# Layer 0's input weights and tables by converting transfers from GpSimd's queue, with conditioning matmuls in column groups and eight staging slots

### What does this kernel compute?

```python
# x (8, 4096, 1024), c (8, 1024), ctx (8, 256, 1024), c_ctx (1024,)
def adaln(cond, w, b):                       # w (1024, 3072)
    m = silu(cond) @ w + b
    return split(m, 3)                       # shift, scale, gate

for layer in (0, 1):
    shift, scale, gate = adaln(c, ada_w[layer], ada_b[layer])
    shift_c, scale_c, gate_c = adaln(c_ctx, ada_w[layer], ada_b[layer])
    h = rms_norm(x, norm_g[layer]) * (1 + scale) + shift
    if layer == 0:
        u, v, g_a, x_b, g_b = split(h @ w_in_ab)          # five blocks of 512
        v = layer_norm(v, v_g) in chunks of 128 tokens
        y_a = u * (spatial_w @ v + spatial_b) * silu(g_a)
        y_b = real(fft2(x_b over tokens and 128 channels)) * silu(g_b)
        y = concat(y_a, y_b) @ w_out_ab                   # the same for ctx with the _c values
        ctx = ctx + gate_c * y_ctx
    else:
        q, k, v, g = split(h @ w_in_c)                    # window attention with 2-D rotary, sinks
        y = (attention * silu(g)) @ w_out_c               # keys and values of ctx too
    x = x + gate * y
return rms_norm(x, final_g)
```

### What does the change do?

- *Conditioning.* `scdup` has 16 + 16 columns instead of 64 + 64, and matmul k writes PSUM partitions 32 (k % 4) to 32 (k % 4) + 31, so that four partial sums stand in four column groups. The transposes become matmuls with a selector of two columns (`sel2`), which sums the four groups; `bcast` becomes a full matmul with a selector of 128 equal columns (`selx` or `selg`) and a one-row matmul that adds the bias. The bias is no longer added in the copy out of PSUM: it is loaded once as columns (`bT`, a new input) and as rows (`brow`).
- *Slots.* Layer 0's conditioning has 8 slots instead of 4; the first 8 blocks are asked for without a wait, the x tiles before the small tables.
- *Weights.* `win` is filled by five converting transfers of whole blocks from GpSimd's queue, the first after conditioning block 6 has landed, then two in flight. `CASTS` and `win_load` go. The tables come by converting transfers from GpSimd's queue too.
- *Order.* Conditioning blocks 8 to 11 wait only for blocks 0 to 3's matmuls. Layer 1's first block comes later behind its load. `wt` and `wc` are interleaved with three empty entries each. The `xrl` steps stand after the first and second `gb` of m = 7.

```diff
-    scdup0, modg = b.t("scdup", [128, 8, 128]), b.t("modg", [128, D])
+    scdup0, modg = b.t("scdup", [128, 8, 32]), b.t("modg", [128, D])
...
     awst0 = [b.t("awst%d" % i, [128, 8, 256]) for i in range(4)]
+    b = Map(nc, stg_at, 24576)
+    awst0 += [b.t("awst%d" % i, [128, 8, 256]) for i in (4, 5, 6)]
+    b = Map(nc, r2.at + 10240, 8192)
+    awst0 += [b.t("awst7", [128, 8, 256])]
...
-        extra = [("cnorm", 0), ("cnorm", 1), ("tabl", "tabc"), ("tabl", "tabi"), ("tabl", "fc"), ("adal", (0, 9))]
-        extra += [("tab", "tabc"), ("adal", (0, 8)), ("tab", "tabi"), ("adal", (0, 10)), ("tab", "fc"), ("adal", (0, 11))]
+        extra = [("adal", (0, 8)), ("cnorm", 0), ("adal", (0, 9)), ("cnorm", 1), ("tab", "tabc"), ("adal", (0, 10))]
+        extra += [("adal", (0, 11)), ("tab", "tabi"), ("tab", "tabii"), ("tab", "fc")]
...
-        extra += [("adal", (1, 0)), ("adal", (1, 1))]
+        extra += [("adal", (1, 0)), ("adal", (1, 1))] + [("", 0)] * 5
...
         for k in range(8):
-            extra += [("wt", k)] + ([("wlt", k + 2)] if k < 6 else [])
-        for i in range(5):
-            extra += [("wc", i)] + [("", 0)] * 6
+            extra += [("wt", k)] + ([("wlt", k + 2)] if k < 6 else []) + ([("wc", k // 2)] if k < 8 and k % 2 == 0 else []) + [("", 0)] * 3
+            extra += [("wc", 4)] if k == 7 else []
...
                 main += [("v", 4 * m + j), ("gb", (m, j))]
-            if m == 7:
-                main += [("xrl", jc) for jc in range(4)]
+                if m == 7 and j < 2:
+                    main += [("xrl", 2 * j), ("xrl", 2 * j + 1)]
...
-        first, rest = main[:24], main[24:]
-        out = [("norm", t) for t in range(4)] + [("turn", (0, h)) for h in range(4)] + first
+        for i, after in ((3, ("norm", 5)), (4, ("norm", 7))):
+            main.insert(main.index(after) + 1, ("win", i))
+        first, rest = main[:26], main[26:]
+        out = [("norm", t) for t in range(4)] + [("win", i) for i in range(3)] + [("turn", (0, h)) for h in range(4)] + first
...
             for k in range(8):
-                i = e.matmul(out=P.f[z][:, 0:256], lhsT=scd_[l][:, k, :], rhs=st[:, k, :], start=k == 0, stop=k == 7)
+                g = 32 * (k % 4)
+                i = e.matmul(out=P.f[z][g:g + 32, 0:256], lhsT=scd_[l][:, k, :], rhs=st[:, k, :], start=k < 4, stop=k >= 4)
...
-                i = e.transpose(out=P.f[z][:, j * 128:(j + 1) * 128], in_=mod[:, ch * 128:(ch + 1) * 128], identity=identF[:])
+                i = e.matmul(out=P.f[z][:, 2 * j:2 * j + 2], lhsT=mod[:, ch * 128:(ch + 1) * 128], rhs=sel2[:], start=True, stop=True)
...
-            e.matmul(out=P.f[z][:], lhsT=onesF[p0:p0 + 1, :], rhs=mod[p0:p0 + 1, c0:c0 + 512], start=True, stop=True
+            e.matmul(out=P.f[z][:], lhsT=selg[:] if key[0] == "gc" else selx[:], rhs=mod[:, c0:c0 + 512], start=True, stop=False)
+            e.matmul(out=P.f[z][:], lhsT=selx[p0:p0 + 1, :], rhs=row[p0:p0 + 1, b0:b0 + 512], start=False, stop=True
                      ).then_inc(P.full[z], 1)
...
+            elif w == "win":
+                if k == 0:
+                    e.wait_ge(*C.at("aw", (0, 6)))
+                elif k >= 2:
+                    e.wait_ge(*C.at("wl", k - 2))
+                blk = WIN0[k]
+                e.dma_start(out=ap(win, blk * 4096, [[1, 4096]]), in_=d_win0.ap()[:, blk * 4096:(blk + 1) * 4096]
+                            ).then_inc(*C.landed("wl", k, k))
...
+                elif k == 4:
+                    e.wait_ge(*C.at("wot", 7))
...
         for cb in range(4, 8):
-            e.wait_ge(*P.filled(("ada", 0, cb - 4)))
-            ada_load(0, cb, 4)
-        for i in range(4):
-            win_load(i)
+            ada_load(0, cb, 8)
```

More of the change, by code:

```diff
@@ L439, in build @@
     WIN1 = (2, 0, 1, 3, 4)
-    WIN0 = [(blk, kh) for blk in (3, 1, 4, 2, 0) for kh in range(2)]
+    WIN0 = (3, 1, 4, 2, 0)
     def pe(e):
@@ L494, in weights @@
         def weights(blk):
-            for kh in range(2):
-                e.wait_ge(*C.at("wcast" + "ad"[WIN0.index((blk, kh)) % 2], (blk, kh)))
+            e.wait_ge(*C.at("wl", WIN0.index(blk)))
         def turn_pair(key, j_of, xs, ks, nt):
@@ L511, in pe @@
             ada(0, cb)
+        e.wait_ge(*C.at("sel", 0))
         for q in range(4):
@@ L796, in act @@
     def act(e):
-        def cast(blk):
-            i = WIN0.index((blk, 0))
-            e.wait_ge(*C.at("wl", i))
-            e.copy(out=ap(win, blk * 4096, [[1, 2048]]), in_=ap(awst0[i % 4], 0, [[1, 2048]])).then_inc(*C.done("wcasta", (blk, 0)))
         def silu(key, dst, nt):
@@ L809, in act @@
         for w, k in S1:
-            if (w, k) in CASTS:
-                cast(CASTS[w, k][0])
             if w == "norm":
@@ L945, in dve @@
     def dve(e):
-        def cast(blk):
-            i = WIN0.index((blk, 1))
-            e.wait_ge(*C.at("wl", i))
-            e.tensor_copy(out=ap(win, blk * 4096 + 2048, [[1, 2048]]), in_=ap(awst0[i % 4], 0, [[1, 2048]])
-                          ).then_inc(*C.done("wcastd", (blk, 1)))
         def scdup_of(l):
-            e.tensor_copy(out=scd_[l][:, :, 0:64], in_=ap(sc, 0, [[1, 8], [0, 64]]))
-            e.tensor_copy(out=scd_[l][:, :, 64:128], in_=ap(sc, 8, [[1, 8], [0, 64]])).then_inc(*C.done("scdup", l))
+            e.tensor_copy(out=scd_[l][:, :, 0:16], in_=ap(sc, 0, [[1, 8], [0, 16]]))
+            e.tensor_copy(out=scd_[l][:, :, 16:32], in_=ap(sc, 8, [[1, 8], [0, 16]])).then_inc(*C.done("scdup", l))
         def ada(l, cb, dst):
             z, n = P.of(("ada", l, cb))
-            e.wait_ge(*C.at("aw", (l, cb)))
             e.wait_ge(*P.filled(("ada", l, cb)))
-            e.tensor_tensor(out=dst, in0=P.f[z][:, 0:256], in1=adab_[l][cb % len(adab_[l])][:], op=ALU.add).then_inc(P.free[z], 1)
+            e.tensor_copy(out=dst, in_=P.f[z][:, 0:256]).then_inc(P.free[z], 1)
         def modT_of(l, q):
@@ L1006, in dve @@
         e.tensor_copy(out=identB[:], in_=identF[:]).then_inc(*C.done("identB", 0))
+        e.tensor_reduce(out=sel2[:], in_=ap(identF, 0, [[16, 2], [32, 4]]), axis=mybir.AxisListType.X, op=ALU.add).then_inc(*C.done("selr", 0))
+        e.wait_ge(*C.at("selr", 0))
+        e.tensor_copy(out=selx[:], in_=ap(sel2, 0, [[0, 128]]))
+        e.tensor_copy(out=selg[:], in_=ap(sel2, 1, [[0, 128]])).then_inc(*C.done("sel", 0))
         e.wait_ge(*C.at("sc", 0))
@@ L1257, in vrstd @@
             e.tensor_tensor(out=s[:, 9:10], in0=s[:, 8:9], in1=mhalf[:, 0:1], op=ALU.pow).then_inc(*C.done("vrs", tag))
-        e.memset(mhalf[:], -0.5)
-        e.memset(onesF[:], 1.0).then_inc(*C.done("ones", 0))
-        e.wait_ge(*C.at("ones", 0))
+        e.memset(mhalf[:], -0.5).then_inc(*C.done("half", 0))
+        e.wait_ge(*C.at("half", 0))
         for w, k in S1:
@@ L1451, in sp @@
                     e.wait_ge(*P.filled(("ada", 1, cb - 2)))
-                ada_load(l, cb, 4 if l == 0 else 2)
+                ada_load(l, cb, 8 if l == 0 else 2)
+                if l == 1 and cb == 0:
+                    e.dma_start(out=brow1[0:1, :], in_=bass.AP(d_ada_b, 4 * D, [[0, 1], [1, D]])).then_inc(*C.landed("brow", 2, 0))
+                    e.dma_start(out=brow1[64:65, :], in_=bass.AP(d_ada_b, 5 * D, [[0, 1], [1, D]])).then_inc(*C.landed("brow", 3, 0))
+                    e.dma_start(out=bT1[:], in_=d_bT.ap()[1]).then_inc(*C.landed("brow", 4, 0))
             elif w in ("wol", "wlt"):
```

91 lines of the change are left out of this document (34 added, 57 removed).

### What does the profiler show before the change?

One profiled execution on the slowest core, in us unless ns is written; L12 is line 12 of the kernel. 1 busy time (PEld: TensorE's weight loads), 2 busy tenths in 40 slices (PEclk: granted clock), 3 DMA queues, 4 the chain that ended last, 5 costly groups with the idle time before them and its releaser, 6 DMA issues.

```text
span 1410.9 us, 31148 instructions; the slowest of 8 cores (1386.5 to 1410.9 us)
## 1 busy us (share of the span) xinstructions
PE 1288.8 (91%) x9596; PEld 709.8 (50%) x9596; DVE 809.0 (57%) x1643; ACT 665.0 (47%) x1149; POOL 429.0 (30%) x565
## 2 busy tenths in 40 slices
PE   4887999979999796779999999999999999999985
PEld 3633455536664344634555555555555555555543
DVE  0345216642324342736777777777777777777763
ACT  1142113312121213515666666666767666666774
POOL 0014106612123521013334243333333343433321
PEclk9777779989999997989999999999999999999997
DMA  9876214345563578441102120211112021202001
GB/s 270 297 255 206 95 38 143 103 116 174 164 195 100 132 139 220 161 170 46 46 31 77 46 75 33 74 48 46 61 52 71 31 76 46 76 32 76 17 32 46
DMA packets 60334, 145.16 MB, mean 103 GB/s; under 512 B 5648, under 2 KB 38032, under 8 KB 53392
## 3 DMA queue, kind: packets, MB, share of 16 engines
q1 hardware_dynamic: 59456, 137.93, 30.0%
q0 software_dynamic: 720, 5.24, 2.2%
HBM read 114.98 MB, written 33.42 MB: 105 GB/s over the span
## 4 chain that ended last, share of the span: by engine, by line
PE 79%; DMA 8%; issue 3%; DVE 3%; POOL 3%; SPq 2%; ACT 1%; DVEq 0%; POOLq 0%; ACTq 0%
PE p L726 20%; PE p L491 10%; PE p L755 10%; PE p L791 8%; PE p L707 8%; PE p L773 6%; PE p L458 5%; PE p L483 5%; DMA s_adabl<-ada_b 1%; DMA yT_scratch<-s_ya 1%; DMA xb_scratch<-s_xbo 1%; PE p L783 1%; DMA s_adab<-ada_b 1%; PE p L715 1%; PE p L735 1%
## 5 line engine op out<-in xcount | busy, mean ns | idle before, releaser
L921 ACT ACTIVATE s_PT<-p 128x512 bf16<-128x512 f32 x632 | 356.1, 600 | 195.2 <-PE p L755 184.3
L726 PE MATMUL p<-s_winc,s_hTl 128*128 128x512 bf16 x1280 | 296.5, 379 | 0.0
L1358 POOL TENSOR_TENSOR s_og<-s_on,s_sgl 128x256 bf16<-128x256 f32 x128 | 94.0, 735 | 356.8 <-DVE s_on L1230 356.8
L726 PEld LDWEIGHTS p<-s_winc,s_hTl 128*128 128x128 bf16 x1280 | 125.3, 98 | 147.6 <-issue 0.8
L491 PE MATMUL p<-s_hT,s_win 128*128 128x512 bf16 x768 | 189.8, 399 | 6.9 <-ACT s_win L800 6.0
L483 PE MATMUL p<-s_win,s_hT 128*128 128x512 bf16 x512 | 128.5, 405 | 22.5 <-DVE s_vh L1002 14.1
L1214 DVE TENSOR_TENSOR s_PT<-s_PT,s_maskb 128x512 bf16<-128x512 bf16 x248 | 126.0, 518 | 30.5 <-ACT s_PT L921 29.0
L755 PE MATMUL p<-s_qT,s_kTd 128*128 128x512 bf16 x376 | 128.5, 382 | 2.0 <-ACT s_PT L921 0.9
L707 PE MATMUL p<-s_wout,s_yTg 128*128 128x512 bf16 x504 | 122.1, 386 | 8.2 <-DMA s_yTg<-yT_scratch 8.2
L491 PEld LDWEIGHTS p<-s_hT,s_win 128*128 128x128 bf16 x768 | 76.3, 101 | 103.2 <-issue 41.1
L791 PE MATMUL p<-s_wo,s_ogT 128*128 128x512 bf16 x512 | 122.5, 383 | 1.5 <-ACT s_ogT L928 1.5
(11 more groups left out here) (171 smaller groups left out, 1972.5 us busy)
## 6 DMA issues: line engine op xcount, KB each, us to landing
s_xt<-x SPq DMA_DIRECT2D x32, 512.0 KB, 7.2
s_x1t<-x SPq DMA_DIRECT2D x32, 512.0 KB, 3.6
out<-s_x1t SPq DMA_DIRECT2D x32, 512.0 KB, 2.7
s_awst<-ada_w SPq DMA_DIRECT2D x12, 1024.0 KB, 12.5
s_awstl<-ada_w SPq DMA_DIRECT2D x12, 1024.0 KB, 6.1
s_awst<-w_in_ab SPq DMA_DIRECT2D x10, 1024.0 KB, 10.5
s_yTg<-yT_scratch SPq DMA_DIRECT2D x14, 512.0 KB, 4.9
s_winc<-w_in_c POOLq DMA_DIRECT2D x5, 1024.0 KB, 10.6
```

The lines of the kernel that those rows point to most:

```text
L726: i = e.matmul(out=P.f[z][:], lhsT=hT1[k % 2][:, kk, :], rhs=winc[:, blk, kk, :], start=kk == 0, stop=kk == 7)
L921: e.activation(out=pt[:], in_=P.f[z][:], func=AF.Exp, scale=0.125).then_inc(P.free[z], 1)
L1358: e.tensor_tensor(out=og[t % 2][:, kh * 256:(kh + 1) * 256], in0=on_t[kh % 2][:], in1=sg1[t % 3][:, kh * 256:(kh + 1) * 256], op=ALU.mult) ...
```

### How long did it take before?

| | us |
|---|---|
| median of 3 runs | 1413.77 |
| lowest, highest | 1411.69, 1415.47 |
| profiled execution | 1412.41 |
| its span, slowest core (core 0) | 1410.9 |
| spans of the 8 cores | 1386.5 to 1410.9 |
| TensorE busy | 1288.8 (91%) |
| VectorE, ScalarE, GpSimd busy | 809.0, 665.0, 429.0 |
| share of the 16 DMA engines, hardware queue | 30.0% |

### Faster or slower?

Run time went down by 5.1%.

| | before | changed |
|---|---|---|
| first comparison, median us | 1412.73 (4 runs) | 1341.55 (4 runs) |
| ratio, 95% interval | | 0.9491, 0.9449 to 0.9533 |
| again, on another occasion | 1402.03 (11 runs) | 1342.68 (6 runs), ratio 0.9557, 0.952 to 0.9594 |
| a third time | 1402.61 (9 runs) | 1338.15 (5 runs), ratio 0.954, 0.9521 to 0.956 |
| profiled execution | 1412.41 | 1338.15 |

What follows compares the result with a forecast made beforehand. Transfers were taken to bound the kernel up to 100 us, TensorE after it. The terms summed to -54.4 us from 1412.4, giving 1360 after the median adjustment; own range 1345 to 1375, wider range 1338 to 1395.

Steps and rivals of the forecast that it cites:

- part 3: Conditioning matmuls in four column groups: 9 pass times instead of 16 per block, -7.4 us in layer 0, -23 in layer 1.
- Part 1: The front: slots for all eight conditioning blocks and converting weight transfers bring the last weight block forward, -12 us.
- the prediction's own sign: Wrong if the clock behind 205 us is lower, or a new wait over 10 us stands in the first 560 us.
- Part 2: Block row 1: earlier loads and moved table casts halve the 5.9 us wait for the context's turned tile, -3 us.
- Broadcasts +9: Gate row broadcasts: a full matmul and a one-row one replace one one-row matmul, eight times, costing 9 us.
- Layer 1's selectors +3: Layer 1's selector matmuls: 32 weight loads instead of 16, costing 3 us (0 to 6).
- Part 4: Layer 1's conditioning transfers: first block asked for ten steps ahead, waits fall from 10.6 to about 5 us, -6.
- Part 5: Scaling of wo1: GpSimd multiplies spread over two block rows shorten TensorE's wait for the centred v, -10 us.
- Part 6: Turn to the Fourier stage: XR transfers moved before the last three gate stores, -5 us (0 to -8).
- The rival on the other side: Clock behind 205 us: a lower mean grant eats the gain, at 0.89 near 1425 us; chance 0.03.

Runs made afterwards that it cites:

- the neighbours' kernel: The changed kernel with conditioning matmuls 0 and 1 in column group 0, 2 and 3 in group 1, and so on; 1337.9 us.
- The old order: The changed kernel with wt and wc one after the other as before and the XR loads after the last gb; 1346.48 us.
- the three with an edited front: The changed kernel with selectors early and small tables late, 1341.84 us; with fewer bytes ahead of the last weight block, 1339.8; that plus earlier fourth and fifth weight transfers, 1340.38.

### Why was the prediction right and where it failed?

**The failed step** is in part 3: "If matmuls start in order ... 9 pass times ... I take 9". A block takes 1.00 us, not 1.94. The trace after shows four passes per pass time, the neighbours' kernel that order does not decide. For sixteen blocks this is 15 us at the full clock, 18 with the slow blocks of core 0. This equals the distance from 1360 to 1342, but in part by luck. The forecast started from 1412.4, in an execution with two cores at 0.79, and on the other occasions the kernel before takes 1402 to 1405; its gain of 54 stands against 61 to 64. So some 10 of the 18 us are the starting point's clock, and the 15 of this step are partly cancelled by parts 4 to 6, which brought 7 to 10 where 21 were counted. "TensorEngine Tiling (Array Packing)" of the Trainium skill, section Overview, has up to 4x, and the trace agrees: 3.45 / 1.00. The start in program order that "TensorE: Matmul & The Clock Gate" of the Trainium skill, Part 3, The mechanism, speaks of would, by the working of part 3, have made a block of four groups 1.94 us long, and 1.03 was measured even with neighbours in one group; the measurement decides.

**Part 1**, -12: right in its size, wrong in its reason. On core 1 the last block was met at 89.49 (88 said), 10.8 before core 0's 100.25; on core 2 block row 1 began 11.4 earlier. But the slots that I let hold blocks 4 to 7 held nothing. The conditioning ends sooner in part because these blocks, 17.14 us of TensorE, now take 1.9 each while they land, and in part because their loads go out sooner, without the bias loads between them. The eighth landed at 44.01, not 39.6; I had left out the context's 1.05 MB, asked for at 24.80 and in flight beside it (12.05 MB at 0.302 are there at 43). The selectors took 6.96 us where I had 5.3. The first projection came at 60.29, not 54. None of this mattered, as the last block hangs on the DMA engines, which was the right half of the argument: full until 90 us. The casts put back give 7.0 of core 1's time back at this point, so about half of what was gained here came with the converting transfers, and little of it shows at the end. By the letter of the prediction's own sign a wait over 10 us was to mean that it is wrong, and there is one, 13.3 us before block 4: it is the earlier wait of 9.44 grown by the shorter blocks, and costs nothing. Core 1, changed:

```profile
50.00:60.00 10.00, 7.96 (x54) 7.35 (x53) 5.30 (x16) 0.00 (x0) 0.53 (x1) 1.00 1.01 203
...
70.00:80.00 10.00, 8.79 (x40) 3.81 (x40) 2.70 (x5) 4.35 (x8) 3.25 (x7) 1.00 1.03 220
80.00:90.00 10.00, 5.85 (x26) 2.54 (x27) 5.20 (x10) 0.00 (x0) 2.35 (x6) 0.94 1.00 231
90.00:100.00 10.00, 10.00 (x58) 4.91 (x57) 3.85 (x7) 2.61 (x5) 0.91 (x1) 0.89 0.08 28
```

**Part 2**, -3: the wait for the context's tile went from 5.9 to 2.6, right.

**Part 3 otherwise.** Broadcasts +9: L485 and L486 stand 0.95 to 1.03 us apart, eight times, about +8. Layer 1's selectors +3: four groups of 0.95 to 1.00 us, where four transposes were 0.60; +1.6. Right in kind.

**Part 4**, -6: 10.6 became 6.0, and one wait that I had not seen, 2.6 us of the first block for VectorE's copy into `scdupl`. Net -2.

**Part 5**, -10: waits for v fell by 7.5, the longest is 3.5, not under 3. The old order gives back 5 to 8 us, so together with part 6 it is worth about that, less than the 15 I had.

**Part 6**, -5: from the end of the last u matmul (538.80 and 466.74) to the first M2 it was 15.5 and is 12.3, and to the padding 16.7 and is 14.1: -3.

**Their sum on core 2** between block row 1 and the Fourier stage: -39.2 (16 blocks by 2.45), +8, +1.6, -7.0 (waits for v, 12.6 to 5.6), -4.8 (layer 1's loads, 9.9 to 5.1), +2.6, -2.1 (context tile), +2.3 (turned tiles) make -38.6; measured -44.0. The 5.4 us left I cannot pin down. The granted clock may be part: 0.95 to 0.98 from 205 to 310 us would be 3. By the experiments the column groups are worth 34 to 37 us, the order of the second half 5 to 8, the converted input weights 2 to 6 and the slots nothing. The rest of the 61 to 64, some 10 to 23 us, was not taken apart: no run puts back the bias loads, the table casts, the order of the first loads or the old place of layer 1's first block.

**The rival on the other side** (a lower clock behind the front) did not come: 0.96 to 1.00 on every core from 100 to 450 us and 1.00 after 560. Only the stretch between, 450 to 560, has 0.86 to 0.91, and core 2 had 0.91 there before as well. Why the changed kernel is granted 0.90 to 1.00 where the other has 0.72 to 0.83 from 64 to 100 us is open. Neither the narrow passes nor the casts are the sole cause, as the kernels without either still have 0.83 to 0.95.

### What carries over to other kernels?

Matmuls with few output rows belong in column groups, in any order: four groups of 32 rows gave 3.4 times the rate here, in f32, and cost one summing matmul afterwards. Before moving work out of a front, ask what the last transfer in it hangs on: here ten us at the first projection were worth nothing, as the last weight block was met between 87 and 92 us on core 1 in the changed kernel and in the three with an edited front, and block row 1 began between 108.74 and 111.12. And look at every core of the trace that you predict from: the slowest one may be slow by its clock.

### What did the runs show of the hardware that I had not expected?

- Four f32 passes in four column groups run together in the time of one full-width pass, 0.216 us at 256 columns, whatever their order (1.07 and 1.09 us for 16 passes).
- 32 passes with a full f32 weight load and 2 columns cost 6.96 us behind short, spaced blocks and 3.71 behind 15 us of steady work: 0.22 and 0.12 us each, nearly the ratio of the clock's two levels, though the granted clock shows no such difference.
- A converting transfer moves no fewer engine microseconds for landing half the bytes: from 50 to 60 us GpSimd's queue took 80.6% of the engines for 1.37 MB landed, 6.2 us for each block.
- The same kernel's cores 0 and 1 were granted 0.79 for 100 us in one execution and 0.95 in another; its median moved by 7 to 11 us between the first comparison and the others.
